# Layer 1's gates from Tanh and Identity on ScalarE with an add and a product on GpSimd

## What was changed

With z the biased projection, silu(z) = z (1 + tanh(z/2)) / 2. ScalarE now writes tanh(z/2) and z as two float32 tiles, GpSimd adds 1 to the first and multiplies the two into the gate tile. The factor 1/2 is moved to the softmax's denominator: the column of ones behind v is 2, and the sink's term is doubled. Two slots of the tanh and z tiles are used in turn, so ScalarE waits for GpSimd's product of two pieces before. The gate steps are not held back any more; `junk`, the output of the squares that nobody reads, becomes int8 to free space.

```diff
-    "z": [("ACT", "zs", 0.1)],
+    "z": [("ACT", "zs", 0.1), ("POOL", "zp", 2.2)],
...
-        if what == "sv" and j == 1:
-            table = now + 3.0
...
-            if name == "zs" and (i, j // 4) != (0, 0):
-
-                when = max(when, table)
...
-    junk = sbuf(a1, "junk", [128, 1024], BF16)
+    junk = sbuf(a1, "junk", [128, 1024], I8)
+    tz = sbuf(a1, "tz", [128, 2, 2, 512], F32)
...
@@ ScalarE @@
             if what == "zs":
                 if i == 0 and j == 0:
                     layer0_done(e)
-                if i >= 3 and j == 0:
-                    e.wait_ge(*sig["gate"].of(4 * (i - 3) + 3))
+                    act(hbz[:], cst[:, C_BZ:C_BZ + 8], AF.Copy, scale=0.5).then_inc(*sig["hbz"].inc(0))
+                    e.wait_ge(*sig["hbz"].of(0))
+                if 8 * i + j >= 2:
+                    e.wait_ge(*sig["zp"].of(divmod(8 * i + j - 2, 8)))
                 e.wait_ge(*mm.of(("zl", i, j)))
-                act(zg[:, i % 3, j, :], ps[:, bank_of[("zl", i, j)], :], AF.Silu, bias=col(C_BZ + j)).then_inc(
+                act(tz[:, j % 2, 0, :], ps[:, bank_of[("zl", i, j)], :], AF.Tanh, scale=0.5, bias=hbz[:, j:j + 1]).then_inc(
+                    *sig["zs"].inc((i, j, "t")))
+                act(tz[:, j % 2, 1, :], ps[:, bank_of[("zl", i, j)], :], AF.Identity, bias=col(C_BZ + j)).then_inc(
                     *sig["zs"].inc((i, j)))
@@ VectorE @@
-        e.memset(vaug[:, :, :, :, 64:65], 1.0).then_inc(*sig["init1"].inc("vo"))
+        e.memset(vaug[:, :, :, :, 64:65], 2.0).then_inc(*sig["init1"].inc("vo"))
...
-                    tt(sm.unsqueeze(2), pv[:, :, 64:65], es[:, m % 2, 4 * y:4 * y + 4].unsqueeze(2), ALU.add).then_inc(
-                        *sig["den"].inc(val))
+                    stt(sm.unsqueeze(2), es[:, m % 2, 4 * y:4 * y + 4].unsqueeze(2), 2.0, pv[:, :, 64:65], ALU.mult,
+                        ALU.add).then_inc(*sig["den"].inc(val))
...
             if what == "ga":
-                e.wait_ge(*sig["zs"].of((t, 7)))
+                e.wait_ge(*sig["zp"].of((t, 7)))
@@ GpSimd @@
+            if what == "zp":
+                if i >= 3 and j == 0:
+                    e.wait_ge(*sig["gate"].of(4 * (i - 3) + 3))
+                e.wait_ge(*sig["zs"].of((i, j)))
+                e.tensor_scalar(out=tz[:, j % 2, 0, :], in0=tz[:, j % 2, 0, :], scalar1=1.0, scalar2=None,
+                                op0=ALU.add).then_inc(*sig["zq"].inc((i, j)))
+                e.wait_ge(*sig["zq"].of((i, j)))
+                e.tensor_tensor(out=zg[:, i % 3, j, :], in0=tz[:, j % 2, 0, :], in1=tz[:, j % 2, 1, :],
+                                op=ALU.mult).then_inc(*sig["zp"].inc((i, j)))
```

More of the change, by code:

```diff
@@ L9 @@
 I32 = mybir.dt.int32
+I8 = mybir.dt.int8
 AF = mybir.ActivationFunctionType
@@ L97 @@
     "idf", "mtri", "rs0", "rs", "uhead", "utail", "wtail", "chead", "ctail", "bmul", "ka", "kb", "kr", "kcy", "qad",
-    "dm", "pu", "fin",
+    "dm", "pu", "fin", "zq", "zp", "hbz",
 )
@@ L351, in write_program @@
     frs = sbuf(stack, "frs", [128, 32], F32)
+    hbz = sbuf(stack, "hbz", [128, 8], F32)
     a0 = ExitStack()
```

## What the kernel has to compute

```python
def odd_mixer(y, cos, sin, w_in, b_in, sinks, w_out, b_out):
    proj = y @ w_in + b_in
    q, k, v, z = jnp.split(proj, ...)
    ...
    attn = sliding_window_gqa_sinks(q, k, v, sinks)
    return (attn * jax.nn.silu(z)) @ w_out + b_out

# inside sliding_window_gqa_sinks, for each head and block of 128 queries
    m = jnp.maximum(jnp.max(scores, axis=-1, keepdims=True), sink)
    p = jnp.exp(scores - m)
    denom = jnp.sum(p, axis=-1, keepdims=True) + jnp.exp(sink - m)
    p = (p / denom).astype(v.dtype)
```

## Baseline

| | before |
|---|---|
| time, median of 3 runs | 1554.38 us (1541.71 to 1555.77) |
| the profiled execution: its own time, and span of its slowest core | 1539.81 us, 1538.3 us |
| busy over the span: TensorE, VectorE, ScalarE, GpSimd | 93%, 56%, 46%, 32% |
| chain that ended last, share by engine | TensorE 74%, DMA 8%, VectorE 5%, ScalarE 3%, GpSimd 2% |
| TensorE busy in 1000 to 1200 us | 171.0 of 200 us; granted clock 0.90 to 0.97; DMA share 0.78 to 0.90 |
| TensorE busy in 1200 to 1450 us | 246.8 of 250 us; granted clock 1.00; DMA share 0.52 to 0.69 |
| TensorE busy in 1450 to 1538 us | 56.0 of 88 us; granted clock 0.90, then 0.77 |
| GpSimd and ScalarE busy in 1250 to 1300 us | 25.3 and 37.2 of 50 us |

### Its profile

How to read it: one execution, slowest core, us unless ns; L and a number is a source line. 1 busy time by engine, 2 the same in 40 slices (tenths; PEclk the granted TensorE clock), 3 DMA queues, 4 the chain that set the end, 5 groups by cost and what they waited for, 6 DMA issues and landing times.

```text
span 1538.3 us, 29747 instructions; the slowest of 8 cores (1526.3 to 1538.3 us)
## 1 busy us (share of the span) xinstructions
PE 1435.7 (93%) x8400; PEld 717.8 (47%) x8400; DVE 859.3 (56%) x1605; ACT 704.3 (46%) x1398; POOL 499.0 (32%) x879
## 2 busy tenths in 40 slices
PE   3999999999999999999999999878888999999874
PEld 2444444444444445646555444434444555455432
DVE  3345554554653653645555446246556777776775
ACT  4234343342442443433434323246555777677762
POOL 2421231231331331422323131133535445445334
PEclk9999999999999999999999999989899999999987
DMA  9995442441441442633342394379887666765632
GB/s 164 173 184 95 100 72 49 118 69 49 130 56 48 117 55 49 139 65 94 62 99 53 74 148 98 95 177 159 142 180 162 173 177 169 186 162 160 165 90 89
DMA packets 161575, 178.62 MB, mean 116 GB/s; under 512 B 115480, under 2 KB 125432, under 8 KB 157704
## 3 DMA queue, kind: packets, MB, share of 16 engines
q1 hardware_dynamic: 152776, 134.90, 34.7%
q0 software_dynamic: 8208, 41.42, 18.4%
q10 hardware_dynamic: 432, 0.41, 0.1%
HBM read 122.27 MB, written 67.78 MB: 124 GB/s over the span
## 4 chain that ended last, share of the span: by engine, by line
PE 74%; DMA 8%; DVE 5%; issue 5%; ACT 3%; POOL 2%; SPq 1%; DVEq 0%; ACTq 0%; POOLq 0%
PE ps L646 38%; PE ps L726 14%; PE ps L742 11%; PE ps L823 5%; PE ps L790 3%; DMA PF<-P 3%; DMA y1s<-wpl 2%; DMA out<-h 1%; DMA qT<-qd 1%; PE ps L653 1%; ACT P L830 1%; DMA qd<-qs 1%; ACT L830 1%; DVE SW L1068 1%; PE ps L807 1%
## 5 line engine op out<-in xcount | busy, mean ns | idle before, releaser
L646 PE MATMUL ps<-yT,we 128*128 128x512 bf16 (+1 forms) x3456 | 692.2, 362 | 0.0
L646 PEld LDWEIGHTS ps<-yT,we 128*128 128x128 bf16 x3456 | 337.6, 98 | 344.7 <-issue 4.5
L742 PE MATMUL ps<-yL,w 128*128 128x512 bf16 (+1 forms) x1096 | 253.2, 383 | 2.0 <-DVE y1s L970 1.5
L726 PE MATMUL ps<-wo,big 128*128 128x512 bf16 x1056 | 230.3, 379 | 5.0 <-DVE big L970 3.5
L830 ACT ACTIVATE P<-ps,nm 128x128 bf16<-128x128 f32 x512 | 145.2, 372 | 75.2 <-DVE nm L973 74.7
L970 DVE TENSOR_TENSOR h<-ps,h 128x512 f32<-128x512 f32 x130 | 89.3, 687 | 150.4 <-PE ps L726 136.5
L726 PEld LDWEIGHTS ps<-wo,big 128*128 128x128 bf16 x1056 | 102.9, 98 | 128.5 <-issue 7.5
L1311 POOL TENSOR_TENSOR big<-SW,SZ 128x512 bf16<-128x512 f32 (+1 forms) x72 | 94.8, 1316 | 208.5 <-DVE SW L970 208.5
L742 PEld LDWEIGHTS ps<-yL,w 128*128 128x128 bf16 x1096 | 104.4, 99 | 120.3 <-issue 10.3
L1068 DVE TENSOR_TENSOR_SCAN SW<-SU,wcar 128x512 f32<-128x512 f32 (+1 forms) x72 | 86.4, 1200 | 115.1 <-POOL SU L1294 94.4
L973 DVE SCALAR_TENSOR_TENSOR SZ<-SU,cstt,SZ 128x512 f32<-128x512 f32 (+1 forms) x144 | 101.8, 707 | 78.0 <-ACT SZ L830 66.1
(11 more groups left out here) (108 smaller groups left out, 1467.5 us busy)
## 6 DMA issues: line engine op xcount, KB each, us to landing
h<-x_ext SPq DMA_DIRECT2D x33, 512.0 KB, 6.6
h1d<-h SPq DMA_DIRECT2D x32, 512.0 KB, 2.9
h1d<-rowc POOLq DMA_DIRECT2D x32, 512.0 KB, 8.6
h<-h1d SPq DMA_DIRECT2D x32, 512.0 KB, 5.2
out<-h SPq DMA_DIRECT2D x32, 512.0 KB, 3.8
y1d<-y1s SPq DMA_DIRECT2D x33, 256.0 KB, 2.4
yL<-y1d SPq DMA_DIRECT2D x33, 256.0 KB, 4.4
we<-wB POOLq DMA_DIRECT2D x8, 1024.0 KB, 17.3
```

What stands on the lines that cost most here:

```text
L646: r = e.matmul(out=ps[:, b, 0:n], lhsT=wk[:, kc, :], rhs=src(kc), start=kc == 0, stop=kc == 7)
L726: r = e.matmul(out=ps[:, bk, :], lhsT=big[:, kc, 128 * st:128 * st + 128], rhs=wo[:, kc, 512 * nh:512 * nh + 512], start=o == 0, stop=o == 15)
L742: r = e.matmul(out=ps[:, b, 0:n], lhsT=wk[:, kc, :], rhs=src(kc), start=kc == 0, stop=kc == 7)
```

## Expected

TensorE was taken to set layer 1's pace until 1450 us, with time to win only from 1000 to 1200 and in the tail. Terms of -6 and +2 us gave -4 us; predicted 1550 us, range 1532 to 1570.

## Timing with the edit

The kernel now needs 4.0% more time.

| | before | after |
|---|---|---|
| median | 1548.37 us | 1604.88 us (1596.5 to 1608.16, 6 runs) |
| ratio, 95% interval | | 1.0402 [1.0355, 1.045]: slower |
| profiled execution, span of its slowest core | 1539.81, 1538.3 us | 1605.77, 1604.1 us |
| TensorE busy in 1200 to 1450 us | 246.8 of 250 us | 215.4 of 250 us |
| GpSimd busy over the span | 499.0 us | 673.2 us |

The change costs 4%. The median of the kernel before here is over six runs, and one of the times is much longer than the others (1750.04 us); the ratio leaves disturbed runs out.

What follows compares the result with a forecast made beforehand.

Steps and rivals of the forecast that it cites:

- ScalarE's total stays, and the table loads go: ScalarE, layer 1: second activations for 64 gates add 44 us, dropped table loads save some 41 us; total stays.
- 13 us of TensorE's waits for probabilities and gates go, 6 us net: TensorE, layer 1: half of 14.1 us and most of 6.9 us go; loaded DMA queues take back about half.
- A gate costs GpSimd 1.8 us: GpSimd, layer 1: product 1266 ns plus add put at 0.55 us, 1.8 us a gate, 117 us in all.
- It fits, as the engine is busy half the time: GpSimd, layer 1: the added 117 us fit, though four gates share one 14.5 us block in an in-order queue.
- The waits for the select grow by 2 us: TensorE: its 5.4 us of waits for GpSimd's select grow by 2 us.
- The other side, as named: GpSimd queue: gates behind DMA-waiting selects stop ScalarE, 1 us in each of 32 blocks, 1586 us; slower by over 1%: 0.20.

## Looking back

### Why the time came out on the other side

The cause of the 4%: the change puts 2.77 us per gate, 11 us per four gates, into GpSimd's in-order queue, and the queue no longer keeps up with TensorE. Gates come four at a time, in every second block. Such a block held 5.5 us of work and some 5 us of standing before a select whose input had not landed; with the gates it holds 16.4 us of work and the same standing, and lasts 22.1 us. The block behind it makes part of this good, at 12.1 us, in which GpSimd works for 11.6. The pair takes 34.1 us, where two blocks took 29.4 before. Everything behind the gates in the queue comes late. In the change itself this shows first as ScalarE's stop for GpSimd's product (100.3 us), since tanh has only two slots to be written to, and meanwhile it keeps TensorE from its banks (75.0 us). Where ScalarE does not stop, TensorE waits for the causal select instead (42.1 us with nobody waiting for a gate) and ScalarE for GpSimd's small subtraction (85.9 us). The number that shows it: with ScalarE's part of the change alone the kernel took 0.9994 of the time before, and with the same adds and products put back on a tile that nobody reads, 1.041.

The prediction expected 4 us less, 1550 us, from 6 us saved in TensorE's waits and 2 us lost to a later select. Step by step:

- **ScalarE's total stays, and the table loads go.** Right: 698.6 against 704.3 us busy, one table load in place of 31.
- **13 us of TensorE's waits for probabilities and gates go, 6 us net.** Wrong. With ScalarE's part alone, the waits for probabilities were 13.7 us and those for z pieces 8.5 us, against 18.7 and 7.3 us in the same layer before, so 4 us and not 13 went, and the time was the same within 0.4%. In the stretch from 1000 to 1200 us, where the gain was looked for, TensorE waited 11.8 us for probabilities before and 12.9 us without the loads: the loads were not what these waits came from.
- **A gate costs GpSimd 1.8 us.** Wrong, and the larger part of the miss. The product was read from a row of two-input operations of the same size, 1266 ns, and held (1268). The add was put at half of a bf16 select of 1024 columns, 0.55 us; it measured 1.497 us, 2.7 times that. The select was a row of another operation and type. With the add left out the kernel was slower by 1.0% in place of 4.0%, so the add as a whole is three quarters of the loss.
- **It fits, as the engine is busy half the time.** Wrong too. The busy share left out the 5 us per block in which the queue stands before a select. That time looks idle, but nothing behind the select in the queue can use it. The sum to make was that of the pair of blocks. At the assumed 1.8 us a gate the pair would last 34.1 less four times 0.97, 30.2 us, against 29.4 (an estimate; no run has this price): over already, by 0.8 us, where the true price puts it over by 4.7. With the product alone it comes to 28.1 us by the same estimate. That is within the pace, and the kernel took 0.9979 of the time before with four slots and a product of 1.16 us; with two slots and 1.27 us it took 1.0101, so a queue that fits only just still costs something, or ScalarE's remaining 47.1 us of waits for a slot do. A straight line from this run to the change gives about 2% at 1.8 us, again an estimate.
- **The waits for the select grow by 2 us.** In the change itself they fell, from 8.3 to 3.7 us, since ScalarE's stop for a slot came first. With four slots they were 33.5 us.
- **The other side, as named:** a gate behind a select that waits for its DMA, ScalarE stopping for the gate two before, 1 us in each block, 1586 us. The mechanism is in the trace, 100.3 us of ScalarE's waits in 32 places, and the blocks from 1200 us on were longer by 2.4 us each. But with four slots in place of two these waits were gone and at most 0.6 of the 4.0% came back. It was the first of several waits for one late engine.

Open: the 4.7 us per pair, over 16 pairs, would make 75 us by this estimate, and 62 were lost; the difference was not worked out. Of the 65.8 us by which the profiled core's span grew, TensorE's busy time is 8.7 us (1444.4 against 1435.7, for as many matmuls) and its idle time the other 57.1. The 8.7 go with a slower clock: from 1200 to 1450 us TensorE was busy for 215.4 us at a granted clock of 0.94, and for 246.8 us at 1.00 before. No run separated the clock.

### What to carry to other kernels

An in-order engine that is busy half of the time can still have no room: add up one period of its queue, its work plus the time it stands before a step whose input comes by DMA, and compare with the period of the engine that sets the pace. Take the period long enough that the work repeats, here a pair of blocks and not one. When a wait for a slot heads the list, ask what made the producer late; the run that adds the same work with nobody waiting for it tells a wait from an overfull queue. And price an operation from a row of the same operation and type, or say that the price is open and carry both ends through the sum.

### What the runs showed of the hardware

GpSimd's add of a scalar to 128x512 float32 values took 1497 ns, its product of two such tiles 1268 ns, and 1.16 us where one factor is bf16 (in the kernel with four slots). The Trainium skill (GPSIMD Engine Reference, "Engine selection") has operations with one input as roughly at line rate and those with two inputs as about twice as slow as VectorE's. The measurement decides: here the one with one input is the slower. Why was not tried.

VectorE's subtraction of two bf16 tiles in SBUF took 418 to 460 ns in each of eight instances before, and up to 1989 ns where GpSimd ran at the same time in the kernel whose adds and products nobody reads. One of them:

```profile
1281.43 2.35 POOL L1406 TENSOR_TENSOR h<-h,fgr 128x1024 f32<-128x1024 f32 x1
1282.28 1.79 DVE L976 TENSOR_TENSOR vdif<-vaug 128x520 bf16<-128x520 bf16 x1
1283.74 1.67 POOL L1372 TENSOR_SCALAR dz<-dz 128x512 f32<-128x512 f32 x1
```

It ends about when GpSimd's product does (1284.07 and 1283.78 us), and GpSimd's next add is longer than its mean. This agrees with the Trainium skill (GPSIMD Engine Reference, "Specifications"), by which the two engines contend when a VectorE instruction has two inputs in SBUF. It is a side matter: with the product alone and two slots all eight took 419 to 487 ns, and the kernel was still slower by 1.0%. VectorE's busy time grew by 4.2 us in the change and by 9.8 us in this kernel.
